# ScalarE's order in a two-layer decoder step: the prompt's turned shares ahead of the samples' later exponentials, and the memory's squares in four parts

## What was changed

Two orders on ScalarE change; no instruction is added or removed. In cross-attention the two copies of the prompt's turned shares stand ahead of the exponentials of the sample groups 2 and 3. In the mixing stage the eight pairs of square and scaling of the memory's tiles, which stood behind gate 20, stand two at a time behind gates 20, 21, 22 and 23.

```diff
-                    def squares(name, src, gained, sq=SQ, after=None):
-
-                        for k in range(KD):
+                    def squares(name, src, gained, sq=SQ, after=None, ks=range(KD)):
+
+                        for k in ks:
                             if after:
                                 wait(after, k + 1)
...
                     for k in range(18, len(MIX)):
                         gate_out()
-                        if k == MEM_SQUARES_AT:
-                            wait("load_mem", 16)
-                            squares("mem", c_mem, c_mem, c_mkt)
+                        if 0 <= k - MEM_SQUARES_AT < KD // 2:
+
+                            if k == MEM_SQUARES_AT:
+                                wait("load_mem", 16)
+                            squares("mem", c_mem, c_mem, c_mkt, ks=range(2 * (k - MEM_SQUARES_AT), 2 * (k - MEM_SQUARES_AT) + 2))
                         if k == MEM_SCALED_AT:
...
-                    mem_exps(2)
-                    mem_exps(3)
                     for qt in range(2):
                         wait("ca_pt", qt + 1)
                         copy(c_pt[qt], ps[:, 2 * qt:2 * qt + 2, :].rearrange("p b (h t) -> p b h t", h=4), "ca_ptc")
+                    mem_exps(2)
+                    mem_exps(3)
                     for qt in range(2):
                         wait("ca_o", qt + 1)
```

## The program it belongs to

```python
def _rms_norm(x, g):
    xf = x.astype(jnp.float32)
    y = xf * lax.rsqrt(jnp.mean(xf * xf, axis=-1, keepdims=True) + EPS)
    return (y * g.astype(jnp.float32)).astype(x.dtype)

# in _layer: 4 branches, each with a gate of 1024 columns
    up = jnp.einsum('btnc,ncd->btnd', branches, lp['w_branch'])
    gates = jax.nn.sigmoid(p_gate.reshape(bsz, T, N_BRANCH, D_MODEL))
    mixed = jnp.sum(gates * up, axis=2) @ lp['w_out']
    x = x + _rms_norm(mixed, lp['norm_post_mix'])

    h = _rms_norm(x, lp['norm_pre_ca'])
    qc = (h @ lp['ca_w_q']).reshape(bsz, T, CA_HEADS, CA_HEAD_DIM)
    s = jnp.einsum('bthd,bshd->bhts', qc, mem_k).astype(f32) * CA_HEAD_DIM ** -0.5
    pa = jax.nn.softmax(s, axis=-1).astype(mem_v.dtype)
    ca = jnp.einsum('bhts,bshd->bthd', pa, mem_v).reshape(bsz, T, D_MODEL) @ lp['ca_w_o']
    x = x + _rms_norm(ca, lp['norm_post_ca'])
```

## Where the time went without the edit

| | |
|---|---|
| time, median of 3 runs | 1913.11 us (1911.31 to 1916.32) |
| the profiled execution, its own time | 1909.92 us |
| its span in the profile | 1908.0 us |
| busy: PE, PEld, DVE, ACT, POOL | 95%, 70%, 30%, 24%, 6% of the span |
| chain that ended last | PE 88%, DVE 4%, ACT 3%, issue 3%, DMA 1% |
| mean granted TensorE clock | 0.978 of full speed |

### Profiler output for the unedited kernel

The page is one execution under the profiler, slowest core; times in us unless marked ns, Lnnn a source line. Parts: engine busy times, 40 slices in busy tenths (PEclk is TensorE's granted clock), DMA queues, the critical chain, the costliest instruction groups (busy, mean ns, idle before and its releaser), DMA issues.

```text
span 1908.0 us, 27719 instructions
## 1 busy us (share of the span) xinstructions
PE 1811.6 (95%) x11116; PEld 1335.7 (70%) x11116; DVE 575.1 (30%) x1316; ACT 449.3 (24%) x969; POOL 112.7 (6%) x190
## 2 busy tenths in 40 slices
PE   6999899999999899999999999999999998999997
PEld 5576567767766677777766765677676676777775
DVE  1331247341203344330034212563221231533301
ACT  2233224122122331111032332331311322311100
POOL 1002100010001010000010030000100110100000
PEclk9999979999999999999999998999999999999999
DMA  8513312146335534333174133121543373333431
GB/s 301 175 57 79 126 64 96 63 145 246 133 143 208 207 126 142 133 133 126 55 252 155 39 84 144 57 89 58 228 153 119 132 297 148 110 134 139 147 113 47
DMA packets 67058, 257.84 MB, mean 135 GB/s; under 512 B 8561, under 2 KB 36658, under 8 KB 39666
## 3 DMA queue, kind: packets, MB, share of 16 engines
q1 hardware_dynamic: 55154, 201.62, 29.9%
q0 software_dynamic: 11360, 54.21, 7.7%
q10 hardware_dynamic: 416, 0.25, 0.0%
HBM read 246.85 MB, written 9.19 MB: 134 GB/s over the span
## 4 chain that ended last, share of the span: by engine, by line
PE 88%; DVE 4%; ACT 3%; issue 3%; DMA 1%; SPq 0%; POOL 0%; ACTq 0%; DVEq 0%; POOLq 0%
PE banks L787 39%; PE banks L816 15%; PE banks L738 7%; PE banks L771 6%; PE banks L794 5%; PE banks L735 4%; PE banks L845 3%; PE banks L743 3%; PE banks L1035 1%; PE banks L1004 1%; DVE o_branches L1883 1%; PE banks L1423 1%; PE banks L1442 1%; DMA weight_ring<-in_w 1%; ACT work L1505 1%
## 5 line engine op out<-in xcount | busy, mean ns | idle before, releaser
L787 PE MATMUL banks<-h_normed,weight_ring 128*128 128x288 f32 x1888 | 459.4, 406 | 1.1 <-ACT h_normed L1505 1.1
L787 PEld LDWEIGHTS banks<-h_normed,weight_ring 128*128 128x128 f32 x1888 | 358.6, 190 | 100.4 <-ACT h_normed L1505 1.5
L816 PE MATMUL banks<-h_normed,weight_ring 128*128 128x288 f32 x1024 | 286.5, 424 | 9.4 <-ACT values_by_token L1673 9.3
L816 PEld LDWEIGHTS banks<-h_normed,weight_ring 128*128 128x128 f32 x1024 | 192.4, 195 | 71.7 <-ACT values_by_token L1673 12.7
L787 PE MATMUL banks<-work,weight_ring 128*128 128x288 f32 (+1 forms) x960 | 226.8, 399 | 1.8 <-issue 1.8
L787 PEld LDWEIGHTS banks<-work,weight_ring 128*128 128x128 f32 x960 | 182.2, 190 | 46.1 <-issue 2.6
L1505 ACT ACTIVATE work<-banks 128x512 f32<-128x512 f32 (+8 forms) x204 | 93.9, 460 | 293.2 <-PE banks L743 79.0
L771 PE MATMUL banks<-h_normed,weight_ring 128*128 128x288 f32 x480 | 123.8, 409 | 0.0
L1883 DVE TENSOR_TENSOR squares<-squares 128x288 f32<-128x288 f32 (+2 forms) x40 | 20.3, 508 | 329.4 <-ACT squares L1543 329.2
L771 PEld LDWEIGHTS banks<-h_normed,weight_ring 128*128 128x128 f32 x480 | 88.5, 190 | 30.9 <-issue 9.2
L845 PE MATMUL banks<-h_normed,weight_ring 128*128 128x288 f32 x288 | 79.8, 436 | 25.0 <-DMA weight_ring<-in_w 18.5
(11 more groups left out here) (301 smaller groups left out, 1747.2 us busy)
## 6 DMA issues: line engine op xcount, KB each, us to landing
weight_ring<-in_w SPq DMA_DIRECT2D x172, 1024.0 KB, 4.8
work<-in_mem_k POOLq DMA_DIRECT2D x12, 1024.0 KB, 11.1
work<-in_mem_v POOLq DMA_DIRECT2D x12, 1024.0 KB, 9.7
work<-in_pool SPq DMA_DIRECT2D x128, 80.0 KB, 2.0
weight_ring<-in_pool SPq DMA_DIRECT2D x64, 80.0 KB, 2.0
projected<-in_mem_k POOLq DMA_DIRECT2D x4, 1024.0 KB, 22.5
projected<-in_mem_v POOLq DMA_DIRECT2D x4, 1024.0 KB, 6.9
weight_ring<-in_pool POOLq DMA_DIRECT2D x32, 80.0 KB, 2.3
```

Source lines behind the costliest of these rows:

```text
L787: last = mm(ps[:, bank, 0:width], block_of(first + k), rhs(k), start=k == 0, stop=k == n - 1)
L816: last = mm(ps[:, BANK[g], 0:N], block_of(t[2] + k), H[:, k, :] if t[0] == "gate" else O[:, 2 * n + k, :], start=k == 0, stop=k == t[3] - 1)
```

## On the chip

Faster: a run takes 1.4% less time than it did.

The changed kernel takes 1889.98 us (median of 4 runs, 1888.80 to 1891.53) beside 1914.71 us for the kernel before in the same comparison (4 runs, 1911.31 to 1923.08). The ratio is 0.986, 95% interval 0.9834 to 0.9887: faster by 24.7 us in the medians. The profiled execution took 1891.53 us, its span is 1889.6 us.

What follows compares the result with a forecast made beforehand. TensorE, busy for 95% of the span, was taken to bound the kernel. Savings of 9.8 us (mixing stage), 8.1 (earlier products) and 4.9 (slow products) sum to 22.8 us, giving 1890 us, between 1884 and 1898.

Steps and rivals of the forecast that it cites:

- The mixing stage: Gates after gate 20: two squares and two scalings, about 2 us, fit ScalarE's 4.4 us idle; 4.9 us saved a layer.
- the slower outcome that the prediction allowed: Mixing stage and cross-attention: four gates a layer pay some 2.8 us each, earlier products await value transfers; about 1926 us, chance 0.02.
- The sums of the squares: Mixing stage: the memory's sums are wanted several gates later, so the squares can be spread behind four gates.
- The copies: Cross-attention: first copy done by about 634.3 us, products start about 4.0 us earlier, 8.1 us in both layers.
- The last value load: Cross-attention: it is issued when TensorE frees its slot, so it moves along with the earlier products.
- The clock: Behind both waits: matmuls run slow at a lower granted clock; without the waits this extra time goes too.
- the slow first products: Cross-attention: first 32 products take 3.74 us instead of 5.97 and 6.46, saving another 2.2 and 2.7 us.
- the slow gates: Mixing stage: the gate after the wait takes 5.83 us at a lower clock instead of 4.04; 1.79 us a layer.
- Nothing should take it back: Both places of the change: the whole sum of 22.8 us is kept, as the ring of weights is ahead of TensorE.
- the ring of weights: Mixing stage and cross-attention: the weights' ring is ahead of TensorE at both places, so the gain should stay.

## Review

### Why the prediction was right, and where a step of it was off

**The main cause.** TensorE stood still because ScalarE had work of less hurry in front of a read that TensorE needed. In the mixing stage eight squares and eight scalings held up the read of one gate's bank, and TensorE waited 3.11 us in each layer; in cross-attention four of the samples' exponentials, themselves waiting for VectorE, stood ahead of the copy of the prompt's turned shares, and TensorE waited 4.16 us in each layer. ScalarE's timeline in the kernel before, layer 0, shows both orders: squares and scalings (L1529, L1530) up to the gate's read (L1673), and the samples' exponentials (L1822) up to the copy (L1505):

```profile
429.44 0.42 ACT L1529 ACTIVATE work<-work 128x256 f32<-128x256 f32 x1
...
436.81 0.51 ACT L1530 ACTIVATE work<-work,vectors 128x256 f32<-128x256 f32 x1
437.35 0.41 ACT L1673 ACTIVATE values_by_token<-banks 128x288 f32<-128x288 f32 x1
...
634.89 0.47 ACT L1822 ACTIVATE rwkv_projected<-banks,work 128x256 f32<-128x256 f32 x1 [3.28 <-DVE work L1887]
...
637.06 0.19 ACT L1822 ACTIVATION_READ_ACCUMULATOR rwkv_projected<-banks,work 128x1 f32 x1
637.28 1.02 ACT L1505 ACTIVATE values_by_token<-banks 128x1024 f32<-128x1024 f32 x1
```

The new order removes both waits. With the copies moved alone the kernel took 1903.9 us, with the squares split alone 1903.5, beside 1916.0 before; both together took 1890.0 beside 1914.7. The savings of 12.1 and 12.6 us add up to the 24.7 of the whole change. Place by place the two traces give 22.6 us, beside a forecast of 22.8.

**The mixing stage: right.** The prediction set 2 us of ScalarE's work against its 4.4 us of idle time between gates and expected no wait. After the change the two squares and two scalings end 2.45 us before the next gate, and a gate follows every 4.85 us. With four squares behind each of two gates the time was the same (1891.9 us) and layer 1 showed no wait: what counts is whether the run ends before the next read is due. No gate of the changed kernel paid anything, so the slower outcome that the prediction allowed, with all four gates held up, did not come. A stretch of two gates became 5.07 us shorter in each layer, where 4.9 was forecast. The sums of the squares, which the prediction expected to be wanted later, start at 464.0 us in layer 0, and the last square ends at 446.8.

**The copies: right.** Expected were products about 4.0 us earlier; from the turns to the products it is 2.36 us after 6.36. The samples' exponentials end later by 0.6 us as expected, and their shares are done at 635.3 us, 2.5 us before TensorE asks for them. The last value load moved along with the products: TensorE waits 0.79 us for it in layer 0 where it waited 0.72, and 0.71 in layer 1 where it waited 0.38. In all the way from the turns to the projection became 6.10 and 6.33 us shorter, where 4.0 us for the start and 2.2 and 2.7 us for the slow products were forecast.

The Trainium skill's page "TensorE: Matmul & The Clock Gate" says under "Architectural detail: the array is 16× 32×32, not 1× 128×128" that ScalarE takes its queue strictly in order. The trace before agrees: ScalarE stood idle from 631.6 to 634.9 us in front of the samples' exponentials and took the copy behind them, though the prompt's first turned shares must have lain ready from about 633.3 us on (the changed kernel starts that copy 1.19 us behind the turns' start).

**The clock: the mechanism right, its size not a fixed term.** The prediction counted 4.9 us for the slow first products and 3.6 us for the slow gates, all to be kept. With TensorE kept busy in the gap by throwaway products, and the copies as late as before, the products took 3.84 us in both layers instead of 5.97 and 6.46, with transfers of 426 GB/s beside them: the idle gap was the reason, and not the transfers. That kernel took 1915.4 us beside 1916.0 (ratio 0.9988, 0.9964 to 1.0012), so whether the whole kernel keeps these 4.7 us is open. For the slow gate no such run was made; there the granted clock in the kernel before shows it, 0.74 from 439 to 444 us, while the gate behind the wait ran until 443.64 (third number from the end):

```profile
439.00:444.00 5.00, 5.00 (x17) 3.65 (x16) 0.00 (x0) 0.23 (x1) 0.00 (x0) 0.74 1.01 423
```

But the term was read from one execution, and behind nearly the same wait the price varies: the gate took 5.83 and 5.84 us in the kernel before, and 7.20 in layer 0 and 5.84 in layer 1 where only the copies were moved; the products took 5.97, 6.46, 5.15 and 6.27 us behind a wait of 4.15 to 4.16 us.

The same page of the Trainium skill, "TensorE: Matmul & The Clock Gate", says under "Part 1: The HAM clock gate (the "warmup" mystery)" that the clock has two levels, 1.2 and 2.4 GHz, and that one and the same kernel starts with other counts of slow matmuls from run to run. The trace agrees with the first: the 2 us from 1580.0 us on in the kernel before, among layer 1's slow products, show a granted clock of 0.50, the lower level, and a number between the levels is a mean over both, as the 0.63 of 640 to 644 us, of which the first 3 us show 0.50 and the last one 1.00. With the second the lengths above agree in kind: they vary too, here in the middle of the kernel.

**"Nothing should take it back": this step was too narrow.** The prediction expected that nothing would take the gain back, because the ring of weights is ahead of TensorE at both places; it looked only at transfers. The ring did keep ahead at both places, but in the profiled execution after the change the clock fell elsewhere. The 128 matmuls of layer 1's attention output took 33.00 us instead of 31.31, at 0.79 of the clock in their first 8 us, behind waits of 0.71, 0.56 and 0.53 us; layer 0 of the same execution passed waits of 0.79, 0.56 and 0.53 us at full clock, and so did the kernel before with 0.72, 0.55 and 0.53. At the start of layer 1 the first 36 matmuls behind a wait of 3.6 us for weights took 11.73 instead of 10.75 us. So the profiled spans differ by 18.4 us while the places of the change gained 22.6. That the change brings such falls about is not shown: they come and go in code that it does not touch, and between the medians, 24.7 us apart, nothing shows as taken back.

**What of the total is luck.** The forecast of 1890 us is the 1913.1 us of the kernel before, the median of three runs known at that time, less 22.8; measured were 1890.0 us and a kernel before at 1914.7. That it came out to the microsecond is chance. The waits that went away, twice 3.11 and twice 4.16 us, make 14.5 of the 24.7 us. Where they were left in they hardly vary in the kernels with one part of the change (3.11 us and 4.15 to 4.16), though with throwaway products in the other gap one gate waited 3.58 us. The other 10.2 us stand beside 8.5 that the prediction counted for slow matmuls, and are less certain, because the kernel's time goes with the clock as a whole: of 17 runs of the kernel before the fastest took 1910.25 us at a mean granted clock of 0.979 and the slowest 1925.29 us at 0.969, 15 us for 0.010. By these two the changed kernel's 0.981 beside the median of 0.975 would go with some 9 us, an estimate. How much of that was regained at the two places and how much came by chance elsewhere, the runs do not tell apart.

### What to carry to other kernels

On an engine that works in order, look for what stands in front of each read that the bounding engine waits for, and let work without a near reader be cut into pieces that end before the next such read is due; half of the split was enough here, but the finer one leaves 2.45 us ahead of the next read, room for a transfer as late as the 2.16 us seen once, where the coarser one leaves 0.48. Count the wait itself as saved, and the slow matmuls behind it as a likely extra that one execution cannot size: the clock may fall in another stretch all the same. When two waits are removed, run each removal alone; here they added up, within intervals of some 4 to 5 us.

### What was not expected of the hardware

The clock behind one and the same short pattern of waits fell in some executions and not in others, in code that had not changed: at the attention's output projection it did so in layer 1 of the changed kernel and in layer 0 of the kernel with throwaway products in the gap (waits of 0.69, 0.56 and 0.54 us), and each time the projection took 1.7 us more than 31.3. The load of the memory rows, 1 MB, landed 8.8 us after its issue in layer 0 of the kernel with four squares behind a gate, where ScalarE waited 2.16 us for it, and after 5.3 to 5.9 us in its layer 1 and in both layers of the changed kernel.
